# Order of the first norm's pieces: two rows of each token half first, then whole rows

### What is the reference?

```python
def rmsnorm(x, g):
    xf = x.astype(jnp.float32)
    y = xf * lax.rsqrt(jnp.mean(xf * xf, axis=-1, keepdims=True) + EPS)
    return (y * g.astype(jnp.float32)).astype(x.dtype)
...
for i in range(DEPTH):
    sh1x, sc1x, g1x, sh2x, sc2x, g2x = adaln(c, ada_w[i], ada_b[i])
    sh1c, sc1c, g1c, sh2c, sc2c, g2c = adaln(c_ctx, ada_w[i], ada_b[i])
    hx = rmsnorm(x, norm1_g[i]) * (1 + sc1x) + sh1x
    hc = rmsnorm(ctx, norm1_g[i]) * (1 + sc1c) + sh1c
    (qn_x, qr_x, kn_x, kr_x, v_x), rest_x = mixer_features(hx, *feat_w, rope)   # h @ w_in first
    (qn_c, qr_c, kn_c, kr_c, v_c), rest_c = mixer_features(hc, *feat_w, None)
    ...                                     # attention, pooling, convolution, w_o
    x = x + g2x * conv_ffn(rmsnorm(x, norm2_g[i]) * (1 + sc2x) + sh2x, *ffn_w)
```

### What does the change do?

The list of pieces for the first norm of each layer (norms 0 and 2) begins with rows 0 and 1 of the first 256 tokens, then rows 0 and 1 of the second 256, and goes on with whole rows from row 2. Before, it was row 0 of the first 256, row 0 of the second 256, and whole rows from row 1. The list is thus one piece longer, and the places of the weight splits, modulation steps, sums and squares move one piece on, except that the first TensorE rows step now stands behind piece 0 and the first turn stays at piece 2. In layer 1 one more context update (`side(4)`) stands ahead of the first piece. The norm in the middle of layer 0 (norm 1) keeps the old list.

```diff
--- before.py
+++ after.py
@@ -381,7 +381,9 @@
 
         first, second = nsegs(nn)
         work = [(kk, first) for kk in range(KD)] + [(kk, second) for kk in range(KD)]
-        if nn < 3:
+        if nn in (0, 2):
+            work[0:2] = [(kk, (0, a, a + NX // 2)) for a in (0, NX // 2) for kk in range(2)]
+        elif nn == 1:
             work[0:1] = [(0, (0, 0, NX // 2)), (0, (0, NX // 2, NX))]
         return work
 
@@ -392,9 +394,9 @@
     LAT_TURN = 6
     MIX_ORDER = [7, 6, 0, 1, 2, 5, 4, 3]
     MIX_AT = UNITS - 2
-    NORM_BREAK = (1, 3, 5)
-    SUM_AT = 6
-    ROWS_AT, COPY_AT, TURN_AT = (0, 3, 5, 8, 11, 14), (1, 3, 5, 9, 12, 15), (2, 4, 6, 10, 13, 16)
+    NORM_BREAK = (2, 4, 6)
+    SUM_AT = 7
+    ROWS_AT, COPY_AT, TURN_AT = (1, 4, 6, 9, 12, 15), (1, 4, 6, 10, 13, 16), (2, 5, 7, 11, 14, 17)
     PE_SQUARES = (1, 3, 5)
     DVE_SQUARES = (0, 2, 4, 6, 7)
 
@@ -1086,12 +1088,12 @@
                 root_job(2, 0)
                 for n in range(len(pieces(2))):
                     high(2, n)
-                    if n in (1, 3, 4, 5):
-                        for m in range(2 * (n - 1 - (n > 1)), 2 * (n - (n > 1))):
+                    if n in (2, 4, 5, 6):
+                        for m in range(2 * (n - 2 - (n > 2)), 2 * (n - 1 - (n > 2))):
                             square(2, KD + m, m, NX, NT, Job(dl + KD + m + (m >= 4)))
-                    if n in (2, 3):
-                        split_hi(c0 + n, Job(dl + 16))
-                    if n == 7:
+                    if n in (3, 4):
+                        split_hi(c0 + n - 1, Job(dl + 16))
+                    if n == 8:
                         root_job(2, 1)
             for j in range(4):
                 if j < 3:
@@ -1455,7 +1457,7 @@
             if L == 0:
                 scaled(0, 0)
                 for n in range(len(pieces(0))):
-                    turns = n + 1 in (3, 5, 7)
+                    turns = n + 1 in (2, 4, 6, 8)
                     if turns:
                         low(0, n)
                     if n + 1 < len(pieces(0)):
@@ -1473,26 +1475,27 @@
                     job = Job(dl + KD + m + (m >= 4))
                     job.ready(dve)
                     update_x(m, 0, job, 40, ALL[1:])
-                for m in range(4):
+                for m in range(5):
                     side(m)
                 scaled(2, 0)
-                for m in range(4, 6):
-                    side(m)
+                scaled(2, 1)
+                side(5)
                 low(2, 0)
-                scaled(2, 1)
-                for m in range(6, 8):
-                    side(m)
+                low(2, 1)
                 scaled(2, 2)
-                low(2, 1)
-                for n in range(3, len(pieces(2)) + 1):
+                scaled(2, 3)
+                side(6)
+                low(2, 2)
+                side(7)
+                for n in range(4, len(pieces(2)) + 1):
                     if n < len(pieces(2)):
                         scaled(2, n)
                     low(2, n - 1)
-                    if n < 7:
-                        for m in range(2 * (n - 3), 2 * (n - 2)):
+                    if n < 8:
+                        for m in range(2 * (n - 4), 2 * (n - 3)):
                             add_squares(2, KD + m, NX, NT)
-                    if n in (3, 4):
-                        split_lo(c0 + n - 1)
+                    if n in (4, 5):
+                        split_lo(c0 + n - 2)
             for j in range(3):
                 split_lo(c0 + 4 + j)
             for j in range(3):
```

### What does the profiler show before the change?

The page is one execution under the profiler, slowest core; times in us unless marked ns, Lnnn a source line. Parts: engine busy times, 40 slices in busy tenths (PEclk is TensorE's granted clock), DMA queues, the critical chain, the costliest instruction groups (busy, mean ns, idle before and its releaser), DMA issues.

```text
span 1467.1 us, 20631 instructions
## 1 busy us (share of the span) xinstructions
PE 1419.1 (97%) x7932; PEld 1226.2 (84%) x7932; DVE 1010.6 (69%) x1534; ACT 521.2 (36%) x829; POOL 85.6 (6%) x139
## 2 busy tenths in 40 slices
PE   6999899999999999999999999989999999999998
PEld 4788688878888888888888878868999888888887
DVE  5588988689966666756666688787757555555555
ACT  4352765333322122222121225466445333223222
POOL 0024600000000000000000000350000000000000
PEclk9999999999999999999999999999999999999999
DMA  9742011432634243334333411301022323322324
GB/s 385 281 139 87 1 44 47 141 114 90 212 116 125 82 150 114 100 100 148 122 93 109 136 50 58 115 15 44 15 87 91 101 96 100 100 86 86 110 92 142
DMA packets 42983, 158.62 MB, mean 108 GB/s; under 512 B 5168, under 2 KB 6576, under 8 KB 41776
## 3 DMA queue, kind: packets, MB, share of 16 engines
q1 hardware_dynamic: 42928, 157.87, 32.5%
HBM read 155.76 MB, written 2.10 MB: 108 GB/s over the span
## 4 chain that ended last, share of the span: by engine, by line
PE 85%; DVE 8%; ACT 3%; DMA 2%; issue 2%; SPq 0%; DVEq 0%; ACTq 0%
PE ps L688 67%; PE ps L637 4%; PE ps L639 4%; PE ps L638 4%; DMA ada_step<-in_w_step 1%; PE ps L838 1%; DVE w_lo L1332 1%; DVE tmp L1421 1%; DVE ss L1410 1%; PE ps L651 1%; DVE H_lo L1430 1%; DMA w_raw<-in_w_main 1%; PE ps L857 1%; DVE qn L1608 1%; PE ps L825 1%
## 5 line engine op out<-in xcount | busy, mean ns | idle before, releaser
L688 PE MATMUL ps<-H_hi,w_hi 128*128 128x512 f32 (+1 forms) x1280 | 449.5, 351 | 7.0 <-DVE H_lo L1430 3.7
L688 PE MATMUL ps<-H_lo,w_hi 128*128 128x512 f32 (+1 forms) x1280 | 448.1, 350 | 0.0
L688 PE MATMUL ps<-H_hi,w_lo 128*128 128x512 f32 (+1 forms) x1280 | 447.8, 350 | 0.0
L1021 ACT ACTIVATE w_hi<-w_raw 128x1024 fp32r<-128x1024 f32 x180 | 187.5, 1055 | 423.4 <-PE ps L688 368.6
L688 PEld LDWEIGHTS ps<-H_hi,w_hi 128*128 128x128 f32 x1280 | 243.1, 190 | 41.0 <-issue 3.8
L688 PEld LDWEIGHTS ps<-H_hi,w_lo 128*128 128x128 f32 x1280 | 242.9, 190 | 31.5
L688 PEld LDWEIGHTS ps<-H_lo,w_hi 128*128 128x128 f32 x1280 | 243.0, 190 | 30.9
L1443 DVE SCALAR_TENSOR_TENSOR X<-ps,mod,X 128x512 f32<-128x512 f32 (+1 forms) x296 | 181.0, 646 | 108.3 <-PE ps L688 87.5
L1332 DVE TENSOR_TENSOR w_lo<-w_raw,w_hi 128x1024 fp32r<-128x1024 f32 x180 | 221.5, 1240 | 38.0 <-ACT w_hi L1021 37.1
L688 PE MATMUL ps<-inner_hi,w_hi 128*128 128x512 f32 (+1 forms) x528 | 187.6, 355 | 0.3 <-DVE X L1443 0.3
L688 PE MATMUL ps<-inner_lo,w_hi 128*128 128x512 f32 (+1 forms) x528 | 187.2, 355 | 0.0
(11 more groups left out here) (192 smaller groups left out, 1852.6 us busy)
## 6 DMA issues: line engine op xcount, KB each, us to landing
w_raw<-in_w_main SPq DMA_DIRECT2D x182, 512.0 KB, 3.3
ada_raw<-in_w_ada SPq DMA_DIRECT2D x73, 512.0 KB, 4.2
ada_step<-in_w_step SPq DMA_DIRECT2D x7, 2048.0 KB, 14.9
X<-in_x SPq DMA_DIRECT2D x2, 1024.0 KB, 7.0
cb<-in_cvec SPq DMA_DIRECT2D x2, 1024.0 KB, 7.6
out_x<-X SPq DMA_DIRECT2D x8, 256.0 KB, 4.5
rtab<-in_rope SPq DMA_DIRECT2D x4, 384.0 KB, 7.3
X<-in_ctx SPq DMA_DIRECT2D x2, 512.0 KB, 8.0
```

The source lines that it names most:

```text
L688: ins = pe.matmul(job.ps(a, b), ww[:, wsl], xx[:, xk, a:b], start=first and n == 0, stop=last and n == 2)
L1021: act.activation(w_hi[c % 4][:], w_raw[c % 2][:], ACT.Copy).then_inc(chunk_hi, 1)
```

### How long did it take before?

| what | value |
|---|---|
| time, median of 3 | 1471.04 us (1467.07 to 1471.05) |
| the profiled execution's own time | 1468.96 us |
| its span in the profile | 1467.1 us |
| TensorE (PE) busy | 1419.1 us, 97% |
| VectorE (DVE) busy | 1010.6 us, 69% |
| ScalarE (ACT) busy | 521.2 us, 36% |
| TensorE in the chain that ended last | 85% |
| VectorE in that chain | 8% |

### Faster or slower?

New time over old: 1.0012, so close to no change.

The changed kernel is slower by about 0.12%, where a gain of 0.2 us was forecast: 1471.31 us median of 20 runs (1469.20 to 1472.67) against 1468.49 us of 20 runs of the kernel before (1466.81 to 1471.19). The ratio is 1.0012, 95% interval 1.0007 to 1.0018; it is an estimate of its own from the same runs, and the two medians lie further apart, 2.8 us or 0.19%. The time lies inside the range that was given, though the change went the other way.

A forecast was written before the change was run, and what follows sets the result against it. TensorE was taken to bound the kernel, waiting for VectorE's first pieces at each layer's head. Layer 1's 0.6 us gain less layer 0's 0.4 us loss gave 0.2 us, plus some of the clock's microsecond: 1470.5 us, range 1466.2 to 1472.3.

The forecast's parts named there:

- a gain of 0.2 us: Whole kernel: 0.6 us won in layer 1 less 0.4 us lost in layer 0, clock's microsecond not counted.
- the range that was given: Whole kernel's time: 1466.2 to 1472.3 us, around a forecast of 1470.5 us.
- Layer 0 was to lose 0.4 us: Head of layer 0: TensorE begins unbroken work at 24.0 instead of 23.19 us, less the 0.41 us gap.
- a gap of 0.4 us: Head of layer 0: TensorE's 0.41 us idle between rows step and first piece, expected to go.
- Layer 1 was to win 1.1 us: Head of layer 1: row 1's 1.46 us fills the 2.52 us wait, less 0.3 us delay of the second half.
- The give-back: Layer 1, row 2: half the 1.1 us lost as VectorE reaches its low part later; 0.6 us net.
- Another microsecond was to come: Layer 1, where granted clock was 0.68: another microsecond may come at full clock, if VectorE keeps pace.
- The strongest way to a slower kernel: VectorE late at layer 1's row 2, layer 0's modulation steps 1 us late in each of four: 1475 us; slower 0.03.

### Why was the prediction wrong?

The main cause of the slowdown is the place of the first TensorE rows step in layer 0. The change puts it behind the first piece of the norm. TensorE then waits 2.16 us for that piece, its granted clock falls to 0.50 (1.2 in place of 2.4 GHz), and piece 0 and most of the rows step run at half speed, from 23.99 to about 29.3 us. The head of layer 0, from its first rows step to the first product of the next part, takes 56.92 us instead of 53.45. With three spare products in that wait (their result is overwritten), and nothing else changed, the clock holds and the head takes 54.75 us: 2.17 us of the loss is the clock, and 1.30 us is the order. The change in layer 0 alone gives 1.0015 of the time before (1.0006 to 1.0024), the change in layer 1 alone 1.0000 (0.9991 to 1.0008).

- **Layer 0 was to lose 0.4 us. This is the step that failed.** The forecast had the start of piece 0 right, 24.0 us against 23.99 measured, and saw that TensorE begins its unbroken work later. It priced the longer wait by its length alone, 0.8 us less a gap of 0.4 us, and took the work behind it at the speed of the profile before. It measured 3.47 us. The wait costs its length, and then 2.17 us more in half clock: the products start 0.37 us apart instead of 0.20, and the rows step lasts 3.29 us instead of 1.92. The forecast spoke of the clock only in layer 1, as a gain.
- **The order's own share was undersized too.** At full clock the head takes 54.75 us with the rows step behind piece 0 (and three spare products), and 53.11 us with the step ahead of it (and one): moving the step costs 1.64 us. Against the kernel before, 0.34 us of it is made good by the new list, in which the gap of 0.41 us ahead of piece 0 is gone; 1.30 us is left. Of the 1.64 us, 0.82 us is the later start of the unbroken work (5.91 against 5.09 us into the head), 0.45 us lies in pieces 0 and 1, which the moved step parts, and 0.33 us in piece 2 and a wait behind it. That wait comes at the end of a chain that the forecast did not follow: ScalarE copies the rows out before it makes the high part of piece 2, so pieces 2 and 3 now come after the moved step.
- **Layer 1 was to win 1.1 us by the start of the second half of the tokens, and keep 0.6.** The first part held. The second half starts 887.42 - 877.80 = 9.62 us after the sum that opens the norm, against 884.10 - 874.60 = 9.50 us before, only 0.12 us later, and by then row 1 of the first half is done as well. Row 2 starts 892.28 - 877.80 = 14.48 us after the sum, against 15.49 us before, 1.01 us earlier. The give-back was undersized: TensorE waits 1.92 us ahead of row 2, because VectorE adds squares and splits a weight first. Six profiles have the new order in layer 1. In the two where the clock held behind that wait the head takes 35.73 and 35.81 us, 0.2 to 0.3 us under the 35.99 us before; in the four others half clock follows that wait, and the head takes 36.46 to 36.62 us. The old order took 36.33 us in the profile with the change in layer 0 alone, so it varies by as much. Hence a small gain or a small loss, and 1.0000 in time.
- **Another microsecond was to come if the clock held in layer 1.** It held at 0.99 to 1.00 over 880 to 893 us, where the kernel before had 0.68 over 880 to 886 us, but was 0.77 over 893 to 900 us. The waits moved, and half clock moved with them.
- **The strongest way to a slower kernel was said to be modulation steps that come late one after another, 1 us in each of four.** That did not happen. Row 2 of layer 0 starts 36.78 - 18.07 = 18.71 us into the head, against 15.27 us before, 3.44 us late, and the head ends 3.47 us late: all was lost ahead of row 2, once. The 4 us named were near the loss in this head, for another reason.
- **The time came out near the forecast by luck.** The forecast of 1470.5 us started from 1471.04 us, the median of three runs of the kernel before. Over 20 runs that kernel takes 1468.49 us, and the same forecast from there is about 1468 us, some 3 us below the 1471.31 us measured.

In sum the forecast was 0.2 us faster and the kernel came out slower by 0.12% (0.07 to 0.18%), 1.8 us, and by 2.8 us between the medians. Half clock followed a wait of 2.16 us in two profiles of two, and a wait of 1.34 us in one profile of three. The Trainium skill, in "TensorE: Matmul & The Clock Gate", section "HAM oscillation — how this bites in real kernels", tells of work that starts at half rate after each wait; the waits of its example, for DMA, are longer than the ones here.

### What carries over to other kernels?

Price a wait of TensorE by its length and by the speed of what follows it: here 2.16 us of waiting cost another 2.17 us in half clock. Before moving an instruction out of a wait, ask what kept the engine busy there; a step that seems only to fill a gap may be what holds the clock. To tell clock from order, put spare products (their result is overwritten) into the wait and leave the order alone; three of them parted 3.47 us into 2.17 and 1.30.

### What did the hardware show beyond expectation?

- Half clock need not follow a wait of given length. After the same wait of 1.34 us for the rows step's data the profile of the kernel before and that of layer 1 alone show full clock (the rows step 1.92 us), and the run with the step put back shows 0.69 over 24.0 to 29.3 us (the rows step 3.10 us). The Trainium skill says in "TensorE: Matmul & The Clock Gate", section "What's actually happening", that the chip's watch on activity runs freely and is not set by the kernel's start; the pair of profiles agrees with that, but does not prove it.
- Spare work shortened the head and narrowed the spread of the times. With three products of 0.7 to 0.8 us each in a wait of 2.16 us the head shrank by 2.17 us, and 11 runs lay within 1.9 us (1467.94 to 1469.88) with mean clocks of 0.996 to 0.998; the 20 runs of the changed kernel lay within 3.5 us, with 0.988 to 0.997. With four, which overran the wait by 0.8 us, the head still shrank by 1.4 us.
- With the rows step put back ahead of piece 0 and one spare product in the wait of 1.34 us, the kernel took 0.9989 of the time before (0.9980 to 0.9998), the only one here below it. Where this gain lies is not shown: in its profile the head of layer 0 is 0.34 us shorter than before, and that of layer 1 0.46 us longer. The kernel before with a spare product in its own wait of 1.34 us was not run, so the gain may belong to the product and not to the new list.
